# Expert work of a mixture-of-experts step regrouped from pairs of tiles to quads of tiles

## The chip, the core and the metric

The kernel runs on one core of one Trainium2 chip. The metric is device time in microseconds (us), from start to end of one execution. Engines are named as in the profile: PE (TensorE matmul), PEld (its weight load), DVE (VectorE), ACT (ScalarE), POOL (GpSimd) and SP (SyncE, which here only issues transfers). "SPq" is SP's own instruction queue.

## The reference, cut to what matters

Two layers of a hybrid backbone run on two streams of 128 tokens (256 tokens together, width 1024). Each layer is a token mixer followed by a hierarchical mixture of experts; the change touches only the second part. In numpy terms it is

```python
hid = silu(einsum('bnd,edf->bnef', h, w1)) * einsum('bnd,edf->bnef', h, w3)   # 32 experts, d=1024, f=256
out = einsum('bnef,efd->bnd', hid * gate[..., None], w2)                      # gate: 2 of 32 experts per token
```

All in float32. Each expert has three weight matrices of 1 MiB, so one layer reads 32 x 3 = 96 MiB of expert weights from HBM.

## The kernel before, in words

Everything is scheduled by hand: each engine has one program, and semaphores (`wait_ge`, `then_inc`) order them. An engine's program runs strictly in order, SP's too: a wait of SP holds every transfer written behind it.

Tokens of one expert are packed into a **tile** of 32 columns (`CAP`). Every expert has one base tile (32 tiles), and there are 16 spare tiles for experts with more than 32 tokens. The expert of a spare tile is known only at run time (`eid`); a spare tile that no expert needs has an id of 32, and its transfers are skipped by a condition on SP (they move nothing and count as landed). The matmuls of unused spare tiles are done all the same, on what lies in the ring.

Before, the unit is a **pair** of tiles: 16 base pairs and 8 spare pairs, in the order `ORDER` (line 87), which spreads the spare pairs between base pairs: positions 4, 7, 10, 13, 15, 18, 20 and 22 of 24 are spare. For a pair at position i:

- **Weights** (SP, `weights`, line 609): six transfers of 1 MiB, w1 and w3 and w2 of two experts, into `ring` for even i and `ring_b` for odd i (line 611). Two pairs' weights can lie in the chip at once. The w1 and w3 transfers wait until the up products of pair i-2 are done, w2 until its down products are (line 625). Pairs 0 and 1 are loaded before the expert stage begins (lines 637 and 640). In layer 0, after pair 3, eleven small vectors of the next layer are loaded (line 646), and POOL loads the next layer's operands once pair 1's up products are done (line 686).
- **Up products** (PE, line 1366): 32 matmul calls (64 instructions) into bank 4, the four column groups of the array taking w1 and w3 of the two experts.
- **Gate** (ACT silu, line 911; DVE, line 1793), transposes (line 1373), copy to `hidT` (line 913).
- **Down products** (PE, line 1381): 8 calls (16 instructions) into bank 5.
- **Combine** (PE, line 1341): y is split into a high and a low part (lines 915 and 1799), and 16 matmuls put it back to the tokens in banks 0 to 3. It runs one pair late, behind the next pair's up products.
- **Gather** (PE, line 1329): after the second pair of every four, 32 matmuls collect the tokens of the next four pairs, evacuated by ACT (line 906) and DVE (line 1746); the selection matrices come from `select` (lines 1733 and 1737).

After the last pair, the gated residual (line 1435) and the norm end the layer.

Of the kernel before, what the change touches and what calls it, by code (L numbers as in the profile page):

```python
# [22 lines left out]
ALU = mybir.AluOpType  # L23
# [32 lines left out]
C_ID, C_ONE, C_BLK, C_TF, C_TB, C_MF, C_MB, C_ROT, C_COS, C_SIN, C_T8, C_T4, C_SID, C_END = (  # L56
    0, 128, 256, 384, 512, 640, 768, 896, 928, 1056, 1184, 1248, 1264, 1288)
# [22 lines left out]
BASE_PAIRS = NE // 2  # L80
SPARE_TILES = 16
assert SPARE_TILES >= (2 * T - 1) // (CAP + 1)
PAIRS_E = BASE_PAIRS + SPARE_TILES // 2
SLOTS = PAIRS_E * 2 * CAP
MOST = T // CAP - 1

ORDER = [0, 1, 2, 3, 16, 4, 5, 17, 6, 7, 18, 8, 9, 19, 10, 20, 11, 12, 21, 13, 22, 14, 23, 15]
assert sorted(ORDER) == list(range(PAIRS_E))
BATCH = 4
BATCHES = PAIRS_E // BATCH  # L90
BCOLS = BATCH * 2 * CAP

Y_ORDER = (0, 2, 1, 3)


def batch_runs(b):

    runs = []
    for j, q in enumerate(sorted(ORDER[b * BATCH:(b + 1) * BATCH])):
        if runs and runs[-1][2] + runs[-1][1] == q * 2 * CAP:  # L100
            runs[-1][1] += 2 * CAP
        else:
            runs.append([j * 2 * CAP, 2 * CAP, q * 2 * CAP])
    return runs


def pair_column(i):

    b = i // BATCH
    return sorted(ORDER[b * BATCH:(b + 1) * BATCH]).index(ORDER[i]) * 2 * CAP  # L110
# [33 lines left out]
PER_SLOT = unit_loads(0, 0) + PAIRS_E // 2  # L144
# [3 lines left out]
def constants():  # L148
# [25 lines left out]
    for j, q in enumerate(ORDER):  # L174
        c[:, C_SID + j] = q * 2 * CAP + i % (2 * CAP)
# [27 lines left out]
def build(nc, a, o):  # L203

    ctx = ExitStack()
    with ctx:
# [97 lines left out]
        with ExitStack() as moe:  # L304
# [11 lines left out]
            hid = es("hid", [P, 256])  # L316
            hidT = es("hidT", [P, 2, 2 * CAP])
            gsl = es("gsl", [P, PAIRS_E, 2])
            gs = es("gs", [P, PAIRS_E])
            es("pad", [P, 2])  # L320
# [3 lines left out]
            iota = es("iota", [P, SLOTS])  # L324
# [8 lines left out]
            y_hi = es("y_hi", [P, 512], F32R)  # L333
            y_lo = es("y_lo", [P, 512], F32R)
# [31 lines left out]
        ring_b_landed = [sem(f"ring_b_landed{i}") for i in range(RING)]  # L366
# [25 lines left out]
        iota_ready = signal("iota_ready")  # L392
# [109 lines left out]
        up_psum = signal("up_psum", PAIRS_E)  # L502
        sil_ready = signal("sil_ready", PAIRS_E)
        hid_ready = signal("hid_ready", PAIRS_E)
        hidT_psum = signal("hidT_psum", PAIRS_E)
        hidT_ready = signal("hidT_ready", PAIRS_E)
        down_psum = signal("down_psum", PAIRS_E)
        yhi_ready = signal("yhi_ready", PAIRS_E)
        ylo_ready = signal("ylo_ready", PAIRS_E)
        combined = signal("combined", PAIRS_E - 1)  # L510
# [7 lines left out]
        def pair_wait(eng, l, i, slot):  # L518

            if i % 2:  # L520
                eng.wait_ge(ring_b_landed[slot], (l * (PAIRS_E // 2) + i // 2 + 1) * 16)
            else:
                ring_wait(eng, l, slot, unit_loads(l, slot) + i // 2 + 1)
# [38 lines left out]
        def _(sp):  # L562
# [11 lines left out]
            for l in range(L):  # L574
                def free(g):

                    if g >= RING:
                        sp.wait_ge(*unit_done.at(l, g - RING + 1))
                    elif l > 0:
                        sp.wait_ge(*down_psum.at(l - 1, PAIRS_E - 1))  # L580
# [28 lines left out]
                def weights(i):  # L609

                    into, landed = (ring_b, ring_b_landed) if i % 2 else (ring, ring_landed)
                    q, e, skip = ORDER[i], [0, 1], {}
                    if q < BASE_PAIRS:
                        e = [2 * q, 2 * q + 1]
                    else:
                        v = 2 * (q - BASE_PAIRS)
                        e = [sp.value_load(eid[0:1, v + x:v + x + 1], min_val=0, max_val=NE) for x in range(2)]
                    for m in (W1, W3, W2):
                        for x in range(2):
                            slot = 2 * m + x  # L620
                            if i == 0:
                                last = max(g for g in range(units(l)) if g % RING == slot)
                                sp.wait_ge(*unit_done.at(l, last + 1))
                            elif i > 1 and x == 0 and m != W3:
                                sp.wait_ge(*(down_psum if m == W2 else up_psum).at(l, i - 1))
                            name, k = ("moe_w2", 2) if m == W2 else ("moe_w1" if m == W1 else "moe_w3", KT)
                            if q < BASE_PAIRS:
                                src, skip = a[name][l, e[x]], {}
                            else:
                                src, skip = a[name][l, sp.snap(e[x] % NE)], {"cond": e[x] < NE}  # L630
                            sp.dma_start(into[:, slot, :], src.rearrange("(p k) n -> p (k n)", k=k), **skip).then_inc(landed[slot], 16)  # L631
# [5 lines left out]
                weights(1)  # L637
                for u in range(ADA_UNITS - 4, ada_units(l)):
                    ada_unit(u)
                weights(0)  # L640
                sp.wait_ge(*eid_ready.at(l, 1))
                for i in range(2, PAIRS_E):
                    weights(i)
                    if i == 3 and l + 1 < L:
                        for dst, src in vectors(l + 1):
                            sp.dma_start(dst, src).then_inc(vec_landed.sem, 16)

        @block.gpsimd
        def _(pool):
# [12 lines left out]
            for l in range(L):  # L662
# [19 lines left out]
                pool.iota(iota[:, :], pattern=[[1, SLOTS]], base=0, channel_multiplier=0,  # L682
                          allow_small_or_imprecise_dtypes=True).then_inc(iota_ready.sem, 1)
# [8 lines left out]
        def _(act):  # L692
# [46 lines left out]
            for l in range(L):  # L739
# [161 lines left out]
                def gathered(b):  # L901

                    into = (xn, hT)[b % 2]
                    for j in (0, 2):
                        act.wait_ge(*g_psum.at(l, 4 * b + j + 1))
                        act.activation(into[:, 2 * j:2 * j + 2, :].rearrange("p k t -> p (k t)"), B[6][:, :], ACT.Copy).then_inc(g_even.sem, 1)

                gathered(0)
                for i in range(PAIRS_E):
                    act.wait_ge(*up_psum.at(l, i + 1))  # L910
                    act.activation(sil[64:128, :], B[4][0:64, 0:256], ACT.Silu).then_inc(sil_ready.sem, 1)  # L911
                    act.wait_ge(*hidT_psum.at(l, i + 1))
                    act.activation(hidT[:, :, :].rearrange("p m t -> p (m t)"), B[4][:, 256:384], ACT.Copy).then_inc(hidT_ready.sem, 1)  # L913
                    act.wait_ge(*down_psum.at(l, i + 1))
                    act.activation(y_hi[:, :], B[5][:, :], ACT.Copy).then_inc(yhi_ready.sem, 1)  # L915
                    if i % BATCH == 1 and i // BATCH + 1 < BATCHES:
                        gathered(i // BATCH + 1)
# [17 lines left out]
        def _(pe):  # L935
# [52 lines left out]
            for l in range(L):  # L988
# [331 lines left out]
                def gather(b):  # L1320
# [516 lines left out]
```

## Time and profile before

| | |
|---|---|
| three runs | 1005.09, 1007.42 (median), 1007.64 us |
| profiled execution | 1007.64 us, of which the span of instructions is 1005.5 us |
| mean granted PE clock | 0.898 of full speed |
| expert stage, layer 0 (first ring transfer issued to last down products begun) | 254.28 to 516.44 us |
| expert stage, layer 1 (the same) | 736.01 to 984.14 us |

Read it as two expert stages of about a quarter of the time each, with the mixer of each layer before them. The times in the profile count from the start of the span; about 2 us of the execution lie outside it.

### The profile page before, as it was taken

To read this page: it belongs to the slowest core of one execution; us is meant where nothing else is said; L and a number is where in the kernel's file an instruction comes from. 1 tells how busy PE (TensorE), PEld (TensorE's weight loads), DVE (VectorE), ACT (ScalarE), POOL (GpSimd) and SP (SyncE) were. 2 spreads that over 40 slices of the span, in tenths; PEclk is the share of its full clock that TensorE was granted. 3 is DMA by queue.
4 is the path that set the end of the run, shared out by engine and by line. 5 is a ranking of instruction groups with operands and counts; after the bars stand their busy time and mean duration, and the time that the engine had idled before them with its cause. 6 is when DMAs were issued, how large, how long until landed. Compare 5 with 4: busy or idle time off the path is not lost.

```text
span 1005.5 us, 18531 instructions
## 1 busy us (share of the span) xinstructions
PE 793.9 (79%) x7937; PEld 531.5 (53%) x7937; DVE 479.8 (48%) x1092; ACT 264.0 (26%) x512; POOL 38.4 (4%) x50
## 2 busy tenths in 40 slices
PE   4599898995846767969877998988697778786985
PEld 3289656873523434535445974677553434353543
DVE  1257987327512333433335798933652342342434
ACT  2356315232100101111125831532221111110113
POOL 4000100000300000000000002000000000000000
PEclk9699989985977989998997997999598898897999
DMA  9944945790899989797793476529068998888881
GB/s 349 337 155 144 399 170 184 298 417 30 340 385 425 387 348 425 285 426 316 311 375 105 163 294 242 176 81 423 7 279 341 386 384 347 347 359 338 355 357 68
DMA packets 73293, 290.58 MB, mean 289 GB/s; under 512 B 8650, under 2 KB 33948, under 8 KB 47868
## 3 DMA queue, kind: packets, MB, share of 16 engines
q1 hardware_dynamic: 69174, 284.39, 72.0%
q0 software_dynamic: 1504, 3.45, 1.0%
q10 hardware_dynamic: 2534, 1.56, 0.5%
q8 instruction: 63, 1.03, 0.4%
q14 instruction: 18, 0.15, 0.0%
HBM read 382.28 MB, written 1.47 MB: 382 GB/s over the span
## 4 chain that ended last, share of the span: by engine, by line
PE 42%; DMA 30%; DVE 15%; ACT 6%; SPq 4%; issue 2%; ACTq 0%; DVEq 0%
DMA ring_b<-in_moe_w 15%; PE bank L1366 14%; DMA ring<-in_moe_w 9%; PE bank L1018 6%; PE bank L1381 4%; PE bank L1252 4%; DVE acc L1576 4%; PE bank L1329 3%; DMA ada<-in_ada_w 3%; SPq L631 3%; DMA ring<-in_ada_w 2%; PE bank L961 2%; DVE hid L1793 1%; PE bank L1294 1%; DMA ring<-in_w_in 1%
## 5 line engine op out<-in xcount | busy, mean ns | idle before, releaser
L1793 DVE SCALAR_TENSOR_TENSOR hid<-sil,gs,bank 64x256 f32<-64x256 f32 x48 | 32.7, 681 | 233.5 <-ACT sil L911 233.5
L1366 PE MATMUL bank<-ring_b,xn 128*32 128x256 f32 x768 | 58.7, 473 | 45.4 <-DMA ring_b<-in_moe_w 45.4
L911 ACT ACTIVATE sil<-bank 64x256 f32<-64x256 f32 x48 | 18.0, 376 | 276.8 <-PE bank L1366 276.8
L1366 PEld LDWEIGHTS bank<-ring_b,xn 128*32 128x32 f32 x768 | 31.5, 135 | 76.7 <-issue 68.4
L1366 PE MATMUL bank<-ring,hT 128*32 128x256 f32 x768 | 51.9, 431 | 22.7 <-DMA ring<-in_moe_w 22.7
L1799 DVE TENSOR_TENSOR y_lo<-bank,y_hi 128x512 fp32r<-128x512 f32 x48 | 33.2, 692 | 74.4 <-ACT y_hi L915 74.4
L1576 DVE SCALAR_TENSOR_TENSOR acc<-zp,convT,acc 128x256 f32<-128x256 f32 x120 | 61.8, 556 | 1.9
L1366 PE MATMUL bank<-ring_b,hT 128*32 128x256 f32 x768 | 48.6, 410 | 14.8 <-DMA ring_b<-in_moe_w 14.8
L1252 PE MATMUL bank<-mixT,ring 128*128 128x256 f32 x256 | 56.9, 381 | 2.9 <-DVE mixT L1646 1.8
L1018 PE MATMUL bank<-x_hi,win_hi 128*128 128x256 f32 x192 | 55.4, 289 | 1.7 <-DVE win_lo L1472 1.7
L1341 PE MATMUL bank<-ST,y_hi 64*128 64x256 f32 x384 | 53.0, 305 | 2.9 <-DVE y_lo L1799 2.9
L915 ACT ACTIVATE y_hi<-bank 128x512 fp32r<-128x512 f32 x48 | 28.7, 597 | 101.0 <-PE bank L1381 101.0
L1381 PE MATMUL bank<-ring,hidT 128*32 128x512 f32 x384 | 46.2, 598 | 10.5 <-ACT hidT L913 8.1
L1018 PE MATMUL bank<-x_hi,win_lo 128*128 128x256 f32 x192 | 54.3, 283 | 0.0
L1018 PE MATMUL bank<-x_lo,win_hi 128*128 128x256 f32 x192 | 54.3, 283 | 0.0
L1381 PE MATMUL bank<-ring_b,hidT 128*32 128x512 f32 x384 | 46.2, 598 | 10.1 <-ACT hidT L913 8.1
L1252 PEld LDWEIGHTS bank<-mixT,ring 128*128 128x128 f32 x256 | 48.1, 190 | 10.4 <-DVE mixT L1646 2.6
L1366 PEld LDWEIGHTS bank<-ring,hT 128*32 128x32 f32 x768 | 28.5, 124 | 47.4 <-issue 36.4
L1366 PE MATMUL bank<-ring,xn 128*32 128x256 f32 x768 | 45.5, 390 | 9.5 <-DMA ring<-in_moe_w 9.4
L1329 PE MATMUL bank<-S,h_hi 128*128 128x256 f32 x192 | 52.7, 312 | 0.0
L1341 PEld LDWEIGHTS bank<-ST,y_hi 64*128 64x128 f32 x384 | 36.9, 185 | 23.6 <-issue 18.9
L1366 PEld LDWEIGHTS bank<-ring_b,hT 128*32 128x32 f32 x768 | 29.0, 118 | 38.4 <-issue 27.2
(340 smaller groups left out, 1497.7 us busy)
## 6 DMA issues: line engine op xcount, KB each, us to landing
ring_b<-in_moe_w SPq DMA_DIRECT2D x144, 1024.0 KB
ring<-in_moe_w SPq DMA_DIRECT2D x144, 1024.0 KB
ring<-in_ada_w SPq DMA_DIRECT2D x40, 1024.0 KB
ring<-in_w_in SPq DMA_DIRECT2D x14, 1024.0 KB
ada<-in_ada_w SPq DMA_DIRECT2D x4, 2048.0 KB, 23.6
ring<-in_w_out SPq DMA_DIRECT2D x8, 1024.0 KB
wuq<-in_mla_wuq POOLq DMA_DIRECT2D x2, 768.0 KB, 9.9
ring<-in_w_in SPq DMA_DIRECT2D x2, 640.0 KB
```

Source lines behind the costliest of these rows:

```text
L631: sp.dma_start(into[:, slot, :], src.rearrange("(p k) n -> p (k n)", k=k), **skip).then_inc(landed[slot], 16)
L915: act.activation(y_hi[:, :], B[5][:, :], ACT.Copy).then_inc(yhi_ready.sem, 1)
L961: ins = pe.matmul(bank[CM * t:CM * t + CM, 0:256], condS[:, k, :], w[:, k % 2, t * 256:t * 256 + 256], start=(k == 0), stop=(k == KT - 1))
L1018: ins = pe.matmul(out, weights, moving, start=(k == 0 and j == 0), stop=(k == KT - 1 and j == 2))
L1252: ins = pe.matmul(B[WOUT_BANKS[u]][:, f * T:f * T + T], w[:, k, f * P:f * P + P], mixT[:, k, :], start=(k == 4), stop=(k == 1))
L1329: ins = pe.matmul(B[6 + j % 2][:, (k % 2) * BCOLS:(k % 2) * BCOLS + BCOLS], h_part[:, s, k, :], S[:, s, :], start=(s == 0 and h_part is h_ ...
L1341: ins = pe.matmul(B[k // 2][:, (k % 2) * T:(k % 2) * T + T], y_part[rows, (k % 4) * P:(k % 4) * P + P], ST[rows, i % 2, :], start=False, s ...
L1366: ins = pe.matmul(B[4][CAP * g:CAP * g + CAP, 0:256], tokens[:, k, c:c + CAP], w[:, g, k * 256:k * 256 + 256], start=(k == 0), stop=(k == ...
L1381: ins = pe.matmul(B[5][CAP * g:CAP * g + CAP, :], hidT[:, m, CAP * x:CAP * x + CAP], w[:, 4 + x, m * D + (g // 2) * 512:m * D + (g // 2) * ...
L1576: ins = dve.scalar_tensor_tensor(acc[:, m, :, :], src, w, acc[:, m, :, :], ALU.mult, ALU.add)
L1793: dve.scalar_tensor_tensor(hid[64:128, :].rearrange("s (m p) -> s p m", m=2), sil[64:128, :].rearrange("s (p m) -> s p m", m=2), gs[64:128 ...
L1799: dve.tensor_tensor(y_lo[:, :], B[5][:, :], y_hi[:, :].bitcast(F32), ALU.subtract).then_inc(ylo_ready.sem, 1)
```

## The change

The unit becomes a **quad** of four tiles: 8 base quads and 4 spare quads in the order 0, 1, S, 2, 3, S, 4, 5, S, 6, S, 7 (S is a spare quad). A quad's up products run as two halves p = 0, 1 of two experts each, in banks 4 and 7; its down products cover four experts at once, one half of the columns in bank 5 and one in bank 6; combine uses matmuls over all 128 rows.

The 12 MiB of ring space that held two pairs now hold one quad, in three parts: `ring_b[0:4]` for the up weights of half 0, `ring[0:4]` for those of half 1, and slots 4 and 5 of both for the down weights. Each part is refilled for the next quad when the products that read it are done. SP issues, for each quad, the 4 + 4 up transfers and the 2 + 2 down transfers, in this order. For a spare quad it walks through the same waits and conditions.

On PE, a spare quad's up products are done ahead of the down products of the quad before it. Gather is now two steps of a quarter of a batch in every quad, all through bank 6. The vectors of the next layer are loaded after quad 1, POOL's operands after quad 1's up products. The first selection uses four DVE operations a step in place of two, and one small DVE operation (`posq`) is added before it; the second selection is made before the loop. The next layer's first four input transfers wait for the last up products, the rest for the last down products.

The diff, cut to its core ("..." marks what is left out):

```diff
-ORDER = [0, 1, 2, 3, 16, 4, 5, 17, 6, 7, 18, 8, 9, 19, 10, 20, 11, 12, 21, 13, 22, 14, 23, 15]
-BATCH = 4
+QUAD = 4 * CAP
+ORDER = [0, 1, 8, 2, 3, 9, 4, 5, 10, 6, 11, 7]
+BATCHES = QUADS // 2
...
+                def ring_free(i, slot, freed):
+                    if i == 0:
+                        ...
+                    elif slot in (0, 4):
+                        sp.wait_ge(*freed)
+                def up_weights(i, p, held=None):
+                    if p == 0 and i > 0:
+                        sp.wait_ge(*up_psum.at(l, 2 * i - 1))
+                    for g in range(4):
+                        src, skip = source(("moe_w3", "moe_w1")[(g // 2) ^ p], i, 2 * p + g % 2, held)
+                        if p == 0:
+                            into, landed = ring_b, ring_b_up_landed
+                        else:
+                            ring_free(i, g, up_psum.at(l, 2 * i))
+                            into, landed = ring, ring_landed[g]
+                        sp.dma_start(into[:, g, :], src.rearrange("(p k) n -> p (k n)", k=KT), **skip).then_inc(landed, 16)
+                def down_weights(i, p, held=None):
+                    if p == 0 and i > 0:
+                        sp.wait_ge(*down_psum.at(l, 2 * i))
+                    for x in range(2):
+                        ...
-                for i in range(2, PAIRS_E):
-                    weights(i)
-                    if i == 3 and l + 1 < L:
+                for i in range(1, QUADS):
+                    ...
+                    up_weights(i, 0, held)
+                    up_weights(i, 1, held)
+                    down_weights(i, 0, held)
+                    down_weights(i, 1, held)
+                    if i == 1 and l + 1 < L:
...
-                    pool.wait_ge(*up_psum.at(l, 2))
+                    pool.wait_ge(*up_psum.at(l, 4))
...
+                for i in range(QUADS):
+                    if not spare(i):
+                        up(i)
+                    if i // 2 + 1 < BATCHES:
+                        ...
+                        gather(i // 2 + 1, 2 * (i % 2))
+                    if i > 0:
+                        combine(i - 1)
+                    if i // 2 + 1 < BATCHES:
+                        gather(i // 2 + 1, 2 * (i % 2) + 1)
+                    pe.wait_ge(*hid_ready.at(l, 2 * i + 2))
+                    for m in range(2):
+                        ins = pe.transpose(B[5][:, QUAD * m:QUAD * m + QUAD], hid[:, i % 2, m * P:m * P + P], ident)
+                    ins.then_inc(hidT_psum.sem, 1)
+                    if spare(i + 1):
+                        up(i + 1)
+                    pe.wait_ge(*hidT_ready.at(l, i + 1))
+                    down_wait(pe, l, i)
+                    for half in range(2):
+                        ...
+                        for m in range(2):
+                            for x in range(4):
+                                w = (ring_b, ring)[x // 2]
+                                ins = pe.matmul(B[5 + half][CAP * x:CAP * x + CAP, :], hidT[:, m, CAP * x:CAP * x + CAP],
+                                                w[:, 4 + x % 2, m * D + half * 512:m * D + half * 512 + 512], start=(m == 0), stop=(m == 1))
+                        ins.then_inc(down_psum.sem, 1)
```

`up(i)` waits, for each half p, until that half's four transfers have landed, and then issues the same 32 matmul calls as a pair did. `down_wait` waits until all four down transfers have landed. `down_psum` is raised once for each half, so `down_psum.at(l, 2 * i)` is reached when the down products of quads 0 to i-1 are all done.

## Rows read from the trace of the kernel before

**Rows 1.** The page: busy time of the engines, and the weight queue.

```profile
PE 793.9 (79%) x7937; PEld 531.5 (53%) x7937; DVE 479.8 (48%) x1092; ACT 264.0 (26%) x512; POOL 38.4 (4%) x50
q1 hardware_dynamic: 69174, 284.39, 72.0%
```

**Rows 2.** The page: the chain that ended last, by engine and by line.

```profile
PE 42%; DMA 30%; DVE 15%; ACT 6%; SPq 4%; issue 2%; ACTq 0%; DVEq 0%
DMA ring_b<-in_moe_w 15%; PE bank L1366 14%; DMA ring<-in_moe_w 9%; PE bank L1018 6%; PE bank L1381 4%; PE bank L1252 4%; DVE acc L1576 4%; PE bank L1329 3%; DMA ada<-in_ada_w 3%; SPq L631 3%; DMA ring<-in_ada_w 2%; PE bank L961 2%; DVE hid L1793 1%; PE bank L1294 1%; DMA ring<-in_w_in 1%
```

**Rows 3.** Windows, both expert stages: length, engines' busy us, PE clock, DMA share, GB/s.

```profile
736.01:984.14 248.13, 196.27 (x2416) 112.93 (x2417) 92.34 (x258) 35.34 (x81) 0.00 (x0) 0.92 0.87 356
254.28:516.44 262.16, 196.09 (x2417) 112.95 (x2417) 92.36 (x258) 35.34 (x81) 9.63 (x16) 0.90 0.91 371
```

**Rows 4.** DMA, layer 1's stage: GB/s in 40 slices; the queue's packets, MB, share.

```profile
GB/s 308 427 424 420 428 78 424 429 425 429 279 247 424 424 420 429 116 416 428 419 425 325 213 424 379 209 423 423 427 424 135 363 428 229 341 423 258 310 429 277
...
q1 hardware_dynamic: 12096, 88.09, 86.1%
```

**Rows 5.** DMA, layer 0's stage: SP's queue and POOL's queue.

```profile
q1 hardware_dynamic: 14742, 95.15, 89.0%
q0 software_dynamic: 752, 1.73, 1.8%
```

**Rows 6.** Waits of SP's queue in layer 1's stage: us in total, times, longest.

```profile
SPq L631 <- PE bank L1366: 126.3, 21, 13.8
SPq L631 <- PE bank L1381: 43.1, 22, 2.8
```

**Rows 7.** SP's timeline, two refills after an idle queue: start, us.

```profile
770.82 4.65 SPq L631 DMA_DIRECT2D ring_b<-in_moe_w  x6
...
805.16 4.64 SPq L631 DMA_DIRECT2D ring<-in_moe_w  x6
```

**Rows 8.** PE's timeline, up products: start, us, [wait before them].

```profile
764.57 6.19 PE L1366 MATMUL bank<-ring_b,xn 128*32 128x256 f32 x64 [5.95 <-DMA ring_b<-in_moe_w]
...
783.12 3.66 PE L1366 MATMUL bank<-ring_b,hT 128*32 128x256 f32 x64 [1.23 <-DMA ring_b<-in_moe_w]
...
799.11 5.99 PE L1366 MATMUL bank<-ring,hT 128*32 128x256 f32 x64 [3.92 <-DMA ring<-in_moe_w]
...
818.92 3.66 PE L1366 MATMUL bank<-ring,xn 128*32 128x256 f32 x64 [2.69 <-DMA ring<-in_moe_w]
...
833.73 5.75 PE L1366 MATMUL bank<-ring_b,xn 128*32 128x256 f32 x64 [7.32 <-DMA ring_b<-in_moe_w]
...
868.12 5.62 PE L1366 MATMUL bank<-ring,hT 128*32 128x256 f32 x64 [5.98 <-DMA ring<-in_moe_w]
```

**Rows 9.** PE: transposes of 128x128, gather, down products (timeline and chain in time).

```profile
708.16 3.65 PE L1300 MATMUL bank<-cst,hT 128*128 128x128 f32 x16
...
841.39 1.92 PE bank L1381 x16
843.32 4.10 PE bank L1329 x32
```

**Rows 10.** SP, line 631: duration min/median/max in ns of its ring transfers' issue.

```profile
L631 SPq DMA_DIRECT2D ring<-in_moe_w x144: 73/328/9674, 199.3 to 957.7; - x144
```

**Rows 11.** DVE's timeline, layer 1: the first and the second selection.

```profile
720.10 0.61 DVE L1733 TENSOR_SCALAR S<-iota,pos 128x256 f32<-128x256 f32 x2
720.75 0.88 DVE L1737 SCALAR_TENSOR_TENSOR S<-iota,pos,S 128x256 fp32r<-128x256 f32 x2
...
741.16 0.87 DVE L1733 TENSOR_SCALAR S<-iota,pos 128x128 f32<-128x128 f32 x4
742.07 1.14 DVE L1737 SCALAR_TENSOR_TENSOR S<-iota,pos,S 128x128 fp32r<-128x128 f32 x4
```

**Rows 12.** The chain at the end of layer 1's stage: start, us.

```profile
984.14 1.96 PE bank L1381 x16
...
988.30 4.22 DVE xT L1435 x16
```

More of the change, by code:

```diff
@@ L607, in _ @@
                     load(g % RING, 0, 256, a["w_out"][l, :, u * 256:(u + 1) * 256])
[L609 to L631, printed above, removed]
@@ new lines, in combine @@
+                def combine(i):
+                    last = i == QUADS - 1
+                    for k in range(KT):
+                        if k % 4 == 0:
+                            pe.wait_ge(*ylo_ready.at(l, 2 * i + k // 4 + 1))
+                        for y_part in (y_hi, y_lo):
+                            ins = pe.matmul(B[k // 2][:, (k % 2) * T:(k % 2) * T + T], y_part[:, k * P:k * P + P],
+                                            ST[:, i % 2, :], start=False, stop=last, skip_group_check=True)
+                        if last and k % 2:
+                            ins.then_inc(y_psum.sem, 1)
@@ L1350, in _ @@
                     pe.wait_ge(*hlo_ready.at(l, b + 1))
-                gather(0)
+                for j in range(4):
+                    gather(0, j)
                 for b in range(4):
@@ L1374, in _ @@
                     ins.then_inc(hidT_psum.sem, 1)
+                    if spare(i + 1):
+                        up(i + 1)
                     pe.wait_ge(*hidT_ready.at(l, i + 1))
[L1376 to L1382 removed]
@@ L1383, in _ @@
-                    ins.then_inc(down_psum.sem, 1)
-                    if i % BATCH == 1 and i // BATCH + 1 < BATCHES:
-                        gather(i // BATCH + 1)
-                combine(PAIRS_E - 1)
+                    down_wait(pe, l, i)
+                    for half in range(2):
+                        if half and i // 2 + 1 < BATCHES:
+                            pe.wait_ge(*g_odd.at(l, 2 * (i // 2 + 1) + i % 2 + 1))
+                        for m in range(2):
[4 more added lines that the diff above has]
+                        ins.then_inc(down_psum.sem, 1)
@@ L1388, in _ @@
+                combine(QUADS - 1)
                 feature_sums(l, 2, B[4], Y_ORDER)
@@ new lines, in _ @@
+                placed(0)
+                select(1)
+                for i in range(QUADS):
+                    if not spare(i):
+                        hidden(i)
+                    if i // 2 + 1 < BATCHES:
+                        gathered(i // 2 + 1, 2 * (i % 2) + 1)
+                        if i % 2 and i // 2 + 2 < BATCHES:
+                            select(i // 2 + 2)
+                    if i + 1 < QUADS:
+                        placed(i + 1)
+                    if spare(i + 1):
+                        hidden(i + 1)
+                    for half in range(2):
+                        dve.wait_ge(*yhi_ready.at(l, 2 * i + half + 1))
+                        dve.tensor_tensor(y_lo[:, 512 * half:512 * half + 512], B[5 + half][:, :],
+                                          y_hi[:, 512 * half:512 * half + 512].bitcast(F32), ALU.subtract).then_inc(ylo_ready.sem, 1)
```

289 lines of the change are left out of this document (154 added, 135 removed).

## The prediction

> **What bounds the kernel now.** I read the page first. PE is busy for 79% of the span and the weight queue for 72% [rows 1], so neither share names the limit. The chain that ended last does: PE has 42% and DMA 30%, and the two largest single lines are waits for expert weights and the up products of line 1366 [rows 2]. The change touches only the two expert stages, so I then read those two windows alone. Layer 1's lasts 248.1 us and layer 0's 262.2 us, with PE busy for 196 us in each and DMA at 356 and 371 GB/s on average [rows 3]. In slices the queue runs at 420 to 429 GB/s in most of the stage and falls to as little as 78 in others [rows 4]: transfers come at full rate, with holes. At 428 GB/s one 1 MiB transfer takes 2.45 us. Layer 1 moves 88.09 MB [rows 4], that is 84 transfers: 14 base pairs of six, the other two being loaded ahead and all spare pairs skipped. They need 84 x 2.45 = 205.8 us, so the queue stands still for 248.1 - 205.8 = 42.3 us. Layer 0 moves 95.15 MB on SP's queue [rows 5], 90 transfers and a little of the next layer's input: one spare pair (two experts) is live there. It needs 220.5 us; 262.2 - 220.5 = 41.7 us are left, about 4 of them for POOL's 1.73 MB of operands (at 428 GB/s) [rows 5].
>
> So each stage is **the stream of weights plus its holes**, and PE's work counts only where it makes a hole. A hole opens when SP waits for PE to free ring space: 126 us of waits for line 1366 and 43 us for line 1381 in layer 1, most of them under running transfers [rows 6]. What a refill costs once SP is released: issued at 770.82 [rows 7], its fourth transfer lets PE start at 783.12 [rows 8], 12.3 us for 9.8 us of data, so 2.5 us lost; issued at 805.16 [rows 7], 818.92 [rows 8], 13.76 us, so 4.0 lost. I take the mean, **3.2 us a refill**, and keep both ends.
>
> **The change, part by part.** The bytes stay: 84 and 90 transfers.
>
> *Base quad after base quad.* Twelve transfers take 29.4 us. A quad's PE work is two up halves of 3.66 [rows 8], half a gather (4.10 / 2), a combine of 16 full-height matmuls (like half a gather, 2.05), two transposes (3.65 / 16 x 2 = 0.45) and twice today's 1.92 of down products [rows 9]: 15.7 us. The next quad's first four transfers are released when the first up half is done, some 14 us before the queue runs dry, the other four some 4 us before. No hole. PE work that combine and transposes save lies under the stream and earns nothing.
>
> *Base quad, spare quad, base quad.* This is what counts; there are four in each layer. Set t = 0 where the last down transfer of the base quad lands. Its second up half landed four transfers earlier, at -9.8. PE then does, in its written order: that up half; a gather step, combine, a gather step (1.03 + 2.05 + 1.03 = 4.1); two transposes (0.45); both up halves of the spare quad, pulled forward (2 x 3.66 = 7.3, no wait: skipped weights count as landed); and only then the base quad's down products (2 x 1.92 = 3.84). SP, meanwhile, has walked through the spare quad's up transfers and stands at its down transfers, which wait for these down products; the next base quad's eight up transfers are queued behind that wait, and nothing else is in flight. In the kernel before a spare pair's w2 waited for products two pairs back, so it held nobody for long; the new wait reaches one quad back, and PE has 7.3 us more in front of it.
>
> The up half after its wait costs 3.66 us with the clock at its upper level. Here I choose. PE waits 4 to 6 us before that half (9.8 us between the landings, less the first half's 3.7 to 5.8). After waits of 3.92, 5.95, 5.98 and 7.32 us the same 64 instructions took 5.99, 6.19, 5.62 and 5.75 us; after 2.69 and 1.23 us they took 3.66 [rows 8]. I take 5.8, the rows nearest in waiting time, and keep 3.66 as the low end. The Trainium skill, "TensorE: Matmul & The Clock Gate", section "HAM oscillation — how this bites in real kernels", speaks for the change here: it advises larger contiguous runs of matmul work before a wait on DMA, so that the engine stays warm. By that the half would cost 3.66 and the sum would be 17 us lower.
>
> So down products end at -9.8 + 5.8 + 4.1 + 0.45 + 7.3 + 3.84 = **+11.7**. SP then skips four transfers (73 ns each at least [rows 10], with the register moves between them; 0.5 us as my estimate from that) and refills at 3.2: a hole of **15.4 us**, 61.6 us for four. What follows has no further hole: the next quad's eight up transfers run 19.6 us, longer than the 15.7 us in which PE clears the spare quad.
>
> *Layer 1.* 61.6 + 3.2 for the first refill = 64.8 us in place of 42.3: **+22.5**.
>
> *Layer 0.* The first spare quad has two live experts. Its half-0 transfers land at +9.8, PE reaches its up products there, and the last of its products and the quad's down products end at 9.8 + 5.8 + 3.66 + 3.84 = 23.1 before its two down transfers can be issued: 23.1 - 9.8 + 3.2 = 16.5, one more than the others. With POOL's operands at 4: 61.6 + 3.2 + 4 + 1 = 69.8 in place of 41.7: **+28**.
>
> *The start.* The first selection becomes four operations: 0.87 + 1.14 in place of 0.61 + 0.88 [rows 11], and `posq` about 0.2, on the path to the first gather: 0.7 us a layer, **+1.4**. The second selection lies beside quad 0's up products.
>
> *The end.* After the last transfer, down products take 3.84 in place of 1.92 and half a combine follows; the residual's 4.22 us [rows 12] can begin on the first half's banks about 1 us sooner. I take +1.1 a layer, **+2.2**, between 0 and 3.6.
>
> *What moves at no price.* The vectors (after quad 1, SP) and POOL's operands (after quad 1's up products) enter a queue that is still streaming, as now; behind POOL's wait stands nothing until the next layer. The next layer's input transfers wait for the last up and down products and still queue behind the last weights. Gather through one bank costs waits on ACT's and DVE's copies that the combine covers. If those covers failed, each would add about 1 us in a quad, ahead of the down products.
>
> Sum: 22.5 + 28 + 1.4 + 2.2 = 54 us. The rows are of an execution of 1007.64 us (span 1005.5, 2.1 around it), 0.22 above the median of the runs shown. Forecast: **1062 us**.
>
> The Trainium skill, "DMA: Bandwidth & Descriptors", section "Anatomy of one DMA", puts the fixed cost of a transfer at about 2.0 us and says that DMA engines never wait on semaphores, the issuing sequencer does. The trace agrees on the second (SP's waits); on the first the refills of rows 7 and 8 show 2.5 and 4.0. By 2.0 the sum would be 11 us lower.
>
> **The rivals.**
>
> *Full clock (chance 0.15).* The quads are long enough that the up half after the wait runs at 3.66. The hole is 13.3, eight of them 17 us less: **1045**. For it: two waits of 1.23 and 2.69 us left the clock at its upper level. Against: the waits here are longer. The page of the Trainium skill named above would have it so.
>
> *The spare stage is wholly hidden, faster (0.09).* If PE reached the base quad's down products by the time their weights land, they would end at +3.84 and the hole would be 3.84 + 0.5 + 3.2 = 7.5; eight of them save 63 us and the live one's extra 1, so **998**, since 7.5 beats what pairs lose. It decides at a hole of 15.4 - 54/8 = 8.65, when down products end at +5.0: PE would need the second up half 6.7 us earlier than I have it. For it: pulling the stage forward aims at this overlap, and PE is idle for a fifth of the stage [rows 3]. Against: the idle time lies before the landing at -9.8, and 17.7 us of listed work follow it.
>
> *Lower clock through the spare stage (0.10).* If the clock is low again within the chain, about 2.1 us more in each of eight holes: **1079**. For it: 0.90 and 0.92 of granted clock over the stages [rows 3]. Against: PE works without a pause from -9.8 to +11.7.
>
> *It nets to nothing (0.04).* Holes near 8.65, for example if SP's wait is met earlier than I read: about 1008.
>
> **How the numbers follow.** My case, holes near 15.4, has 0.62; by the refill's ends (2.5 or 4.0, nine or ten of them) it spans 1055 to 1070. The low end of the whole is the full-clock case with refills at 2.5 and nothing at the end, 1045 - 6 - 4 = 1035; the high end the low-clock case, 1080. Left out are the hidden case and the null, 0.13. A difference of 0.3%, 3 us, is about what a measurement of this kernel can tell from no change. Slower takes my case and both clock rivals, 0.87; same 0.04; faster 0.09.
>
> **What would show it.** In the DMA slices of the stages after: four broad holes a layer, each after a base quad that precedes a spare one, none between base quads; the stage of layer 1 near 271 us for the same 88.09 MB. In PE's timeline: the spare quad's up products standing between the weights' landing and the down products. In SP's waits: four long ones on the down products. Wrong if down products of those quads begin right as their last weights land, or if SP's next up transfers are issued before they end.

## The result, and the profile after

The changed kernel took **1073.75 us** (median of four runs, 1068.25 to 1075.02); the kernel before took 1007.33 beside it. The ratio is 1.065, 95% interval 1.0614 to 1.0686: slower by 66 us. The profiled execution is the fastest of the four, 1068.25 us, with a span of 1066.2 us, 60.7 more than the span of before. Its rows are used below, and they fall 5.5 us short of the median.

The page, busy time of the engines, the weight queue and the chain, to be set beside [rows 1, 2]:

```profile
PE 796.1 (75%) x7505; PEld 536.6 (50%) x7505; DVE 434.5 (41%) x934; ACT 260.1 (24%) x488; POOL 36.3 (3%) x52
...
q1 hardware_dynamic: 69174, 284.39, 67.8%
...
PE 39%; DMA 36%; DVE 13%; ACT 4%; SPq 4%; issue 2%; ACTq 0%; DVEq 0%
DMA ring<-in_moe_w 27%; PE bank L1394 13%; PE bank L1060 5%; PE bank L1445 4%; PE bank L1294 3%; DVE acc L1638 3%; SPq L639 3%; DMA ada<-in_ada_w 3%; DMA ring_b<-in_moe_w 3%; PE bank L1376 2%; DMA ring<-in_ada_w 2%; PE bank L1003 2%; PE bank L1405 1%; DMA ring<-in_w_in 1%; PE bank L1336 1%
```

PE's busy time is that of before to within 2.2 us, the bytes are the same, and DVE, ACT and POOL have less to do. The queue has a smaller share of a longer span, and waits for weights in the two rings rose from 15 + 9 = 24% of the chain to 27 + 3 = 30% of a longer one. Time was lost in standing still.

The two expert stages in windows (length, busy us of PE, PEld, DVE, ACT and POOL, PE clock, DMA share, GB/s), beside [rows 3]:

```profile
770.77:1043.67 272.90, 192.90 (x2185) 113.93 (x2177) 66.49 (x165) 32.74 (x68) 0.00 (x0) 0.88 0.79 324
251.95:548.26 296.31, 197.91 (x2184) 116.25 (x2177) 66.54 (x165) 32.75 (x68) 9.62 (x16) 0.84 0.81 328
```

Layer 1's stage is 24.8 us longer, layer 0's 34.2. Layer 0's also begins 2.3 us sooner, the stretch between the stages is 2.9 longer and the tail 1.2: 24.8 + 34.2 - 2.3 + 2.9 + 1.2 = 60.8, the whole difference of the spans but for rounding. The earlier start comes from the mixer, which the change does not touch. The same 32 matmuls there, in the chain of before and then of after (start, us):

```profile
216.06 6.27 PE bank L1294 x32
```

```profile
216.59 3.69 PE bank L1336 x32
```

The granted clock over them was 0.56 before and 1.00 after. Nothing in the change explains this, and no run shows its cause: the quad kernels run below, but for the last order, begin the stage between 250.28 and 254.29 us, with before's 254.28 at the edge of that range.

The DMA view of layer 1's stage (GB/s in 40 slices), beside [rows 4], then of layer 0's with the sum of its packets:

```profile
GB/s 318 430 423 420 258 6 78 423 429 418 423 418 421 420 423 245 2 121 421 427 423 419 423 421 419 423 201 2 131 420 424 423 423 30 4 300 425 423 423 279
```

```profile
GB/s 324 421 422 422 385 403 136 2 177 426 425 421 419 422 421 421 421 135 2 248 429 421 419 420 421 424 422 200 3 157 422 426 422 275 4 150 426 425 422 377
DMA packets 15792, 97.23 MB, mean 328 GB/s; under 512 B 2674, under 2 KB 3883, under 8 KB 4251
```

The many small dips of before are gone, base quad runs into base quad at full rate, and four broad holes stand in their place in each layer. Taken against 423 GB/s, the three slices of each hole lose 15.0, 14.5, 15.1 and 15.1 us in layer 1 (a slice is 6.82 us: (165 + 417 + 345) / 423 x 6.82 = 15.0) and 16.7, 15.5, 15.9 and 14.7 us in layer 0 (7.41 us a slice).

The chain of waits around the first of layer 1's holes (start, us, what):

```profile
794.71 4.92 PE bank L1394 x64
799.63 1.14 PE bank L1376 x8
800.77 1.91 PE bank L1405 x16
802.68 0.91 PE bank L1376 x8
803.59 0.22 PE bank L1433 x2
803.81 0.61 issue
804.42 7.11 PE bank L1394 x128
811.53 3.47 PE bank L1445 x32
...
815.64 0.34 SPq L639
...
819.24 20.20 DMA ring<-in_moe_w
...
839.68 6.35 PE bank L1394 x64
```

And SP's timeline over the same stretch (start, us), with its waits over the whole stage (us in total, times, longest):

```profile
800.09 0.96 SPq L639 DMA_DIRECT2D ring<-in_moe_w  x4
815.02 0.24 SPq L651 DMA_DIRECT2D ring_b<-in_moe_w  x2
815.35 0.24 SPq L651 DMA_DIRECT2D ring<-in_moe_w  x2
815.64 2.04 SPq L639 DMA_DIRECT2D ring_b<-in_moe_w  x4
817.73 2.01 SPq L639 DMA_DIRECT2D ring<-in_moe_w  x4
```

```profile
SPq L639 <- PE bank L1394: 91.5, 13, 10.6
SPq L651 <- PE bank L1445: 90.9, 11, 13.9
```

This is the hole as it was forecast, in the same order. PE does the second up half, gather, combine, gather, transposes, the spare quad's up products (7.11, x128) and then the down products, which end at 815.0. SP skipped the spare quad's second four up transfers at 800.09 and stands until 815.02 at four down transfers that move nothing; right behind them, at 815.64, it issues the next base quad's eight. That is one of SP's long waits on line 1445 (13.9 us at most). The first four of the eight need only `ring_b[0:4]`, which the first half of the spare up products had left at about 808. The granted clock was 0.74 of full speed from 794.71 to 799.63, so partly at the lower of its two levels, and 1.00, the upper level throughout, from 804.42 to 811.53.

### The profile page after: what moved, and what is told of

The parts are those of the page before. It is cut to its first block, busy times and chain, and to the rows that moved or that the text cites. A ratio compares the mean times of both kernels' runs of the same rounds, so it can differ in the third digit from the quotient of the medians.

```text
span 1066.2 us, 17503 instructions
## 1 busy us (share of the span) xinstructions
PE 796.1 (75%) x7505; PEld 536.6 (50%) x7505; DVE 434.5 (41%) x934; ACT 260.1 (24%) x488; POOL 36.3 (3%) x52
## 4 chain that ended last, share of the span: by engine, by line
PE 39%; DMA 36%; DVE 13%; ACT 4%; SPq 4%; issue 2%; ACTq 0%; DVEq 0%
DMA ring<-in_moe_w 27%; PE bank L1394 13%; PE bank L1060 5%; PE bank L1445 4%; PE bank L1294 3%; DVE acc L1638 3%; SPq L639 3%; DMA ada<-in_ada_w 3%; DMA ring_b<-in_moe_w 3%; PE bank L1376 2%; DMA ring<-in_ada_w 2%; PE bank L1003 2%; PE bank L1405 1%; DMA ring<-in_w_in 1%; PE bank L1336 1%
## 5 line engine op out<-in xcount | busy, mean ns | idle before, releaser
L1394 PE MATMUL bank<-ring_b,hT 128*32 128x256 f32 x768 | 60.4, 483 | 60.4 <-DMA ring_b<-in_moe_w 58.6
L1445 PE MATMUL bank<-ring_b,hidT 128*32 128x512 f32 x384 | 88.6, 603 | 12.7 <-ACT hidT L954 6.2
L1394 PE MATMUL bank<-ring,hT 128*32 128x256 f32 x768 | 60.2, 481 | 40.4 <-DMA ring<-in_moe_w 40.4
L1445 PE MATMUL bank<-ring,hidT 128*32 128x512 f32 x384 | 88.5, 603 | 0.0
L1394 PE MATMUL bank<-ring,xn 128*32 128x256 f32 x768 | 55.5, 452 | 28.4 <-DMA ring<-in_moe_w 28.4
L1394 PE MATMUL bank<-ring_b,xn 128*32 128x256 f32 x768 | 55.0, 450 | 26.2 <-DMA ring_b<-in_moe_w 24.7
L1394 PEld LDWEIGHTS bank<-ring,hT 128*32 128x32 f32 x768 | 34.8, 137 | 65.0 <-issue 58.2
L1394 PEld LDWEIGHTS bank<-ring,xn 128*32 128x32 f32 x768 | 31.7, 130 | 50.9 <-issue 41.9
L1445 PEld LDWEIGHTS bank<-ring_b,hidT 128*32 128x32 f32 x384 | 23.0, 111 | 60.6 <-issue 49.0
L1376 PEld LDWEIGHTS bank<-S,h_hi 128*128 128x128 f32 x192 | 37.7, 197 | 22.7 <-DVE y_lo L1881 14.1
```

The costliest lines, as they stand in the source:

```text
L1376: ins = pe.matmul(bank[:, (k % 2) * BCOLS:(k % 2) * BCOLS + BCOLS], h_part[:, s, k, :], S[:, s, :], start=(s == 0 and h_part is h_hi), sto ...
L1394: ins = pe.matmul(B[4 + 3 * p][CAP * g:CAP * g + CAP, 0:256], tokens[:, k, c:c + CAP], w[:, g, k * 256:k * 256 + 256], start=(k == 0), sto ...
L1445: ins = pe.matmul(B[5 + half][CAP * x:CAP * x + CAP, :], hidT[:, m, CAP * x:CAP * x + CAP], w[:, 4 + x % 2, m * D + half * 512:m * D + hal ...
```

## The experiments

Every run has the kernel before beside it, on the same chip. Its median was 1005.45 us beside experiments 1, 2, 3 and 5, 1005.91 beside 4 and 6 to 8, and 1006.45 beside 9; ratios are to these. The changed kernel itself was not run again beside them: differences to its 1073.75 us are across these sets, and between the profiled executions, of which the changed kernel's is its fastest, they come out 2 to 5 us smaller.

**1. SP's order alone.** SP issues the next base quad's up transfers ahead of the spare quad's down transfers:

```diff
-                    up_weights(i, 0, held)
-                    up_weights(i, 1, held)
+                    if spare(i) or not spare(i - 1):
+                        up_weights(i, 0, held)
+                        up_weights(i, 1, held)
+                    if spare(i):
+                        up_weights(i + 1, 0)
+                        up_weights(i + 1, 1)
                     down_weights(i, 0, held)
```

> One change to the quad kernel: SP issues the eight up transfers of the base quad behind a spare quad before it stands at the spare quad's down transfers. My theory (SP's order holds the queue): the refill is released by the spare quad's first up half, about 7.5 us sooner at each of eight spare quads (in layer 1 at about 808.0 in place of 815.6), so about 60 us less: 1010 to 1018 us, and holes of about 7 us in place of 14. Rival (one quad of ring is simply too little, whatever order SP issues in): no change, 1070 to 1076 us.

1022.12 us (1018.48 to 1023.64), ratio 1.0164, 1.0131 to 1.0197: **52 us back** (47 between the profiled executions), though 4 us above the range. SP's timeline of this kernel, at the same hole:

```profile
778.41 0.96 SPq L639 DMA_DIRECT2D ring<-in_moe_w  x4
786.46 2.04 SPq L639 DMA_DIRECT2D ring_b<-in_moe_w  x4
789.91 2.11 SPq L639 DMA_DIRECT2D ring<-in_moe_w  x4
```

The wait between 778.41 and the next live transfer is 8.05 us where it was 15.55, and ends with the first half of the spare quad's up products. Layer 1's stage is 248.50 us by its window, as long as before's 248.13 [rows 3]; layer 0's is 274.20, 22 less than in the change and 12 more than before. So the larger part of the loss is not PE's work as such but its place ahead of a wait in SP's single file. The gain fell short of 60 us in both layers: the holes of layer 1 are 8.0 to 9.1 us by its slices, not 7. In layer 0 the live spare quad pays for the new order as well. Its own down transfers now stand behind eight up transfers, and PE waits 14.84 us before its down products at 335.08; the trace names no releaser for that wait, and the down transfers are what they need.

**2. The pulled stage alone.** The spare quad's up products go back behind the previous quad's down products, on PE, ACT and DVE; SP's order stays that of the change:

```diff
-                    if not spare(i):
-                        up(i)
+                    up(i)
...
-                    if spare(i + 1):
-                        up(i + 1)
```

> One change to the quad kernel: a spare quad's up products stand in their place again, behind the down products of the quad before (PE, ACT and DVE), SP's order as in the quad kernel. My theory: the down products end 7.1 us sooner, but the next base quad's first up transfers then wait for the spare quad's first up half behind them, so only about 4 us are gained at each of seven spare quads and about 12 at the live one: 1030 to 1045 us, and SP's long waits move from the down products to the up products. Rival (the hole is PE's whole work of a spare quad, in whichever order): no change, 1070 to 1076 us. Rival (the pulled stage alone is at fault): eight times 7.1, so 1015 to 1020 us.

1035.68 us (1031.90 to 1038.49), ratio 1.0311, 1.0282 to 1.0340: inside the range. The chain of this kernel at the same hole:

```profile
781.20 3.64 PE bank L1439 x32
784.84 6.95 PE bank L1391 x128
791.80 0.38 SPq L639
```

The down products now run first (3.64) and SP passes the spare quad's down transfers at 784.90, but the next live transfers still wait until the first half of the spare up products is done: SP issues them from 788.35. So only the second half, some 3.5 us, leaves the path of each hole. Layer 1's stage is 258.76 us, 14.1 shorter than in the change, and 4 x 3.5 = 14. Layer 0's is 272.2 from its first issue at 252.57, 24 shorter: there the live quad's down transfers no longer wait for its own up products (issued at 290.49, where the change issued them at 313.88). Pulling the stage forward therefore costs 38 us in the change as it stands (36 between the profiled executions), and undoing it is worth less than reordering SP.

**3 and 4. The clock.** PE is given matmuls of zeros into bank 7 between a base quad's two up halves, while it would wait; first 12 of them, then 20:

```diff
+                        if p and i > 0 and not spare(i):
+                            pe.wait_ge(*hid_ready.at(l, 2 * i))
+                            for _ in range(20):
+                                pe.matmul(B[7][:, :], zero[:, 0:P], zero[:, :], start=True, stop=True, skip_group_check=True)
                         up_wait(pe, l, i, p)
```

> One addition to the quad kernel: in every base quad but the first, twelve matmuls of zeros into bank 7 (overwritten afterwards) stand on PE between the two up halves, to fill the wait. Clock theory: the second half then takes 3.66 in place of about 5.3 us, which is ahead of the down products before each spare quad, so 1.5 us at each of eight: 1058 to 1065 us. Rival (the clock costs nothing here, since the landings set the holes): 1070 to 1076 us.

12 zeros: 1065.09 us (1061.69 to 1068.52), ratio 1.0589, 1.0551 to 1.0627, just above the upper end of the range; four of seven second halves in layer 1 still took 5.2 to 6.4 us.

> The quad kernel with twenty matmuls of zeros between the up halves (twelve in the earlier run, where the clock still fell in most quads because some 4 us of waiting were left behind them). Clock theory: now most second halves take 3.66 us and 10 to 14 us are gained: 1058 to 1063 us. Rival (the earlier run's gain was chance): 1070 to 1076 us.

20 zeros: 1060.55 us (1059.31 to 1065.38), ratio 1.0558, 1.0501 to 1.0615. PE's timeline of the run with 20 zeros (start, us, [wait before]):

```profile
823.55 6.56 PE L1398 MATMUL bank<-ring_b,hT 128*32 128x256 f32 x64 [4.75 <-DMA ring_b<-in_moe_w]
830.04 4.49 PE L1390 MATMUL bank<-zero 128*128 128x512 bf16 x20
834.46 3.66 PE L1398 MATMUL bank<-ring,hT 128*32 128x256 f32 x64
```

The first half, after a wait of 4.75 us, took 6.56; the second, after the zeros, 3.66. Six of layer 1's seven second halves took 3.66, and the seventh, which still waited 3.38 us after its zeros, 5.35; in the change none took 3.66. The granted clock was 0.54 over the first half shown and 1.00 over the second. The clock on this path is worth 1073.75 - 1060.55 = 13 us by the medians, and 9 between the profiled executions, whose two stages are 3.7 and 5.8 us shorter.

**5. No spare quads.** The order is 0 to 7 with nothing between; the kernel leaves out the work of all spare tiles, and with it the transfers of the live ones in layer 0:

```diff
-QUADS = BASE_QUADS + SPARE_TILES // 4
-
-ORDER = [0, 1, 8, 2, 3, 9, 4, 5, 10, 6, 11, 7]
+QUADS = BASE_QUADS
+
+ORDER = [0, 1, 2, 3, 4, 5, 6, 7]
```

> The quad kernel without its four spare quads (the work of tokens beyond 32 of an expert is left out, and in layer 0 the six transfers of the live spare tiles with it). My theory: the base quads alone have no holes, so each expert stage is 84 transfers of 2.45 us, a first refill of 3 to 4 us and, in layer 0, 4 us of operands: about 210 and 214 us; 925 to 935 us in all. Rival (the ring of one quad makes holes between base quads too, of 2 us and more): over 945 us.

933.28 us in one run. The DMA view of layer 1's stage of this kernel (GB/s in 40 slices):

```profile
GB/s 302 420 429 420 414 420 429 426 415 417 426 424 417 417 423 427 420 417 415 429 426 417 414 426 427 415 418 421 430 420 418 414 427 418 420 418 426 421 421 207
```

There is no hole at all; the stage lasts 213.95 us for the same 84 transfers. So base quads alone keep the queue full, and each of the four spare quads costs (272.90 - 213.95) / 4 = 14.7 us in the change.

**6 to 8. Can the spare stage be hidden?** `early` adds to experiment 1 a new place for the pulled stage (transposes and spare up products right behind the base quad's up products, ahead of gather and combine), and an order with the spare quads at odd positions:

```diff
-ORDER = [0, 1, 8, 2, 3, 9, 4, 5, 10, 6, 11, 7]
+ORDER = [0, 1, 2, 8, 3, 9, 4, 10, 5, 11, 6, 7]
...
                     if not spare(i):
                         up(i)
+                    if spare(i + 1):
+                        pe.wait_ge(*ylo_ready.at(l, 2 * i))
+                        transposed()
+                        up(i + 1)
...
```

> Two changes beyond SP's order of the earlier run: the spare quads stand at odd positions (0, 1, 2, S, 3, S, 4, S, 5, S, 6, 7), and PE does the transposes and the spare quad's up products right behind the base quad's, before gather and combine. My theory (the hole ends when the spare quad's first up half does, plus one refill): that half ends at -9.8 + 5.5 + 1.6 + 0.4 + 3.6 = +1.3 us, so holes of about 4.7 us in place of 7 or 8: 975 to 990 us, faster than both kernels. Rival (the refill itself, not its release, is the dear part): 1005 to 1020 us.

1001.30 us (996.62 to 1005.83, ten runs), ratio **0.9956**, 0.9927 to 0.9985; run again later, 1002.29, ratio 0.9964, 0.9944 to 0.9983. It beats both kernels, by some 4 us the one before, but by less than expected. How much of this is the new place and how much the new order was not run apart. Layer 1's stage of this kernel, as a window, then the DMA view of the same stretch, and the chain in its middle:

```profile
741.26:974.89 233.63, 182.63 (x2184) 108.66 (x2177) 65.67 (x165) 32.36 (x68) 0.00 (x0) 0.91 0.93 378
```

```profile
GB/s 304 426 425 422 422 421 419 424 419 419 219 293 425 426 297 323 393 220 404 428 391 330 394 292 422 424 321 408 324 363 428 421 318 414 426 424 421 424 421 241
```

```profile
828.52 6.95 PE bank L1398 x128
...
837.13 7.04 PE bank L1398 x128
...
863.60 6.95 PE bank L1398 x128
```

The stage is 14.5 us shorter than before's, and no slice falls below 219. (Layer 0's, 267.55 by its window, is 5.4 longer than before's, so only part of that shows in the time.) But in the middle the chain holds PE, DVE and ACT and no transfer. What PE waits for from 828.4 to 942.9 (us in total, times, longest):

```profile
PE bank L1380 <- DVE y_lo L1890: 5.9, 3, 2.0
PE bank L1428 <- DVE hid L1870: 3.9, 3, 1.3
PE bank L1454 <- ACT hidT L958: 1.4, 3, 0.5
```

There is no wait for weights. From one base quad's up products to the next it is 35.1 us here (828.52 to 863.60) and 33.6 and 33.5 in the two rounds after it, against 12 x 2.45 = 29.4 us of transfers. **PE's row of work in its written order, with its waits for DVE and ACT, is the bound** where base and spare quads alternate; the waits are 11.2 of the 114.5 us. The expectation had counted holes and not that row.

Two variants followed. `early_mid` splits the eight up transfers around the spare quad's down transfers, so that those of the live spare quad come four transfers sooner:

```diff
+                    if spare(i):
+                        up_weights(i, 0, held)
+                        up_weights(i, 1, held)
+                        up_weights(i + 1, 0)
+                        down_weights(i, 0, held)
+                        down_weights(i, 1, held)
+                        up_weights(i + 1, 1)
+                        continue
...
```

> As the run before, but SP issues the next base quad's second four up transfers behind the spare quad's down transfers, not ahead of them. My theory: only the live spare quad in layer 0 gains, since its down transfers then come four transfers sooner (9.8 us): 966 to 980 us. If SP's wait on the base quad's down products is met too late, four holes a layer come back and it is slower than the run before.

1001.63 us (997.62 to 1003.79), ratio 0.9959, 0.9933 to 0.9984: the total is unchanged, but not its parts. Layer 0's stage is 262.49 us, 5.1 shorter than in `early`, as the theory had it, though by less: a wait of 11.3 us that PE had there in `early` before down products is gone. Layer 1's is 237.74, 4.1 longer; there the second four up transfers stand behind a wait again. So this run does not decide whether PE or the refill is the limit. `early_mid_warm` adds the 20 zeros of experiment 4:

> As the run before, with twenty matmuls of zeros into bank 7 between the two up halves of every base quad but the first. Clock theory: the second half takes 3.66 in place of about 5.3 us, 1.6 us at each of eight spare quads: 955 to 968 us. Rival (no effect of the clock on the holes): as the run before; if the zeros run past the landing, up to 10 us more.

1020.28 us (1016.01 to 1021.21), ratio 1.0133, 1.0078 to 1.0187. The zeros, in the groups of PE's instructions from 740 to 990 us (busy us, mean ns):

```profile
L1399 PE MATMUL bank<-zero 128*128 128x512 bf16 x140 | 31.4, 380 | 0.0
```

As much work was added in `warm20` (31.4 us in layer 1 there too), where it gained 9 to 13 us; here it costs 19 against `early_mid`. In the alternating stretch of `early_mid` the second up halves took 3.64 to 3.66 us without zeros, so there was nothing to gain, and a round from base quad to base quad took 35.2 us on average there and 38.7 with zeros: of the 4.49 us of zeros in a round 3.4 show in its length. PE has little slack in these stretches.

**9. Another order.** If PE is the bound in an unbroken alternation, breaking it up might let PE catch up (beside the order, one wait gets a guard for the first position):

```diff
-ORDER = [0, 1, 2, 8, 3, 9, 4, 10, 5, 11, 6, 7]
+ORDER = [0, 8, 1, 9, 2, 3, 4, 10, 5, 11, 6, 7]
```

> The early version with the four spare quads at positions 1, 3, 7 and 9 in place of 3, 5, 7 and 9, nothing else changed (position 1 lies beside the first quads' loading). Theory: in the early version PE is the bound where base and spare quads alternate without a break (35 us of PE work against 29.4 us of transfers for such a pair, no wait of PE for 115 us in layer 1), so breaking the row of four into two and two, the first of which begins while PE still waits for the first loaded quads, lets PE catch up: 985 to 996 us. Rival: what is left in the early version is not PE's load but the refill after each spare quad and the clock, wherever they stand: 999 to 1004. Other rival: a spare quad at position 1, whose experts are live in layer 0, delays the first loaded base quad there by its own transfers and opens a hole at the start: over 1005.

> The early version unchanged, on the same chip as the spread one: 997 to 1005 us by every theory, so that the two are compared side by side.

1015.95 us (1009.76 to 1017.26), ratio 1.0080, 1.0053 to 1.0108, against 1002.29 for `early` beside it: 14 us the wrong way. SP's timeline of `spread` at the start of layer 1's stage:

```profile
750.45 0.98 SPq L639 DMA_DIRECT2D ring_b<-in_moe_w  x4
753.87 0.96 SPq L639 DMA_DIRECT2D ring<-in_moe_w  x4
758.69 2.74 SPq L639 DMA_DIRECT2D ring_b<-in_moe_w  x4
```

Issues of 0.98 us are skipped ones. The first live transfer leaves at 758.69, 12.4 us after the stage's first up products (746.30); in `early` it leaves 3.8 us after them (741.26, 737.51). A spare quad at position 1 therefore holds the very first refill, 8.6 us in layer 1, behind its up products: the third of the named outcomes by its time (over 1005), but in layer 1, where its experts are not live, as well as in layer 0. The expectation's "no wait of PE for 115 us" holds for weights alone, as the 11.2 us above show. Whether PE would catch up in another order of four spare quads, or with those waits for DVE and ACT shortened, was not tried.

## Why the prediction was right, and where it was off

The direction, the cause and most of the size held: 54 us forecast and 66 measured, 1062 against 1073.75. That lies within 1035 to 1080, but 4 us above the 1055 to 1070 of the main case, in which the execution that the rows are from, 1068.25, still lies.

- *Base after base: no hole.* Right; slices at 418 to 430 GB/s between the holes.
- *The hole, 15.4 us.* Right: 14.5 to 15.1 by slices in layer 1, 14.7 to 16.7 in layer 0. Term by term in the chain quoted above: the second up half 4.92 (5.8 forecast), gather, combine and gather 3.96 (4.1), transposes and the wait for their copy 0.83 (0.45), spare up products 7.11 (7.3), down products 3.47 (3.84): 20.3 against 21.5. SP's skipping took 0.62 (0.5). The refill by the measure of the prediction, from its issue at 815.64 to PE's start on the fourth transfer:

```profile
828.04 5.32 PE L1394 MATMUL bank<-ring_b,hT 128*32 128x256 f32 x64 [3.23 <-DMA ring_b<-in_moe_w]
```

  That is 12.4 us, so 2.6 lost; the seven refills behind skipped spare quads lost 2.6 to 4.0, 3.2 on average, which is the term as it stands. Over all eight transfers it was more: the last landed at 839.44, 23.8 us for 19.6 of data, 4.2 lost. With 4.2 the terms of this hole give 15.3, and its slices 15.0. The fixed 2.0 us of the Trainium skill, "DMA: Bandwidth & Descriptors", section "Anatomy of one DMA — SWDGE (gpsimd) path", which states it for transfers that GpSimd issues, lies below all seven.
- *The second up half at 5.8.* The choice was right. In the eight chains it took 4.92, 5.08, 5.35 and 5.15 us in layer 1, and 6.51, 6.03, 5.95 and 5.86 in layer 0, 5.6 on average, never 3.66. So the full-clock rival fell. The advice of the Trainium skill, "TensorE: Matmul & The Clock Gate", section "HAM oscillation — how this bites in real kernels", to do more matmuls before a wait on DMA, did not help the change here: the larger run of matmuls is split by the wait for its own second weights. Where PE was kept busy across that wait the half did cost 3.66; the whole was worth 9 to 13 us, where the rival was priced at 17.
- *The live quad, one us more.* 16.7 by slices against 16.5 forecast. The spare up products took 9.51 us there (5.8 + 3.66 forecast) behind a wait of 14.06; in the seven other chains they took 7.04 to 7.11, so the rival of a low clock through the spare stage fell too.
- *Layer 1, +22.5; layer 0, +28.* Measured +24.8 and +34.2. The holes sum to 59.7 and 62.8 us, against 61.6 and 62.6 forecast. **What was mis-sized is the rest of the stage**: I replaced before's whole 42 us of idle time by the new holes, but part of that 42 was never holes. Transfers between the holes run at 423 GB/s (420 to 429 in [rows 4], of which I had taken nearly the best), 2.48 us each and not 2.45, which is 84 x 0.03 = 2.5 us in layer 1 and 2.7 in layer 0; and the last slice of layer 1's stage, in which the queue runs out before the last down products start, loses 2.3 us after and 2.1 before [rows 4]. These 4.8 us of layer 1 stay whatever the holes do, and belonged in the new sum; a first refill that lost 1.7 us by the first slice in place of 3.2, and holes 1.9 smaller, took 3.4 of them back. The queues also moved bytes that the sum left out: 88.41 MB in layer 1, where 84 transfers are 88.09, so 0.8 us; in layer 0 97.23 MB, 1.1 more than 90 transfers and POOL's operands, so 2.7 us. With the last slice of layer 0 (0.8 us) and the two at 385 and 403 GB/s (1.0), and its first refill 1.5 smaller as well, both stages are placed to within 0.2 us.
- *The start, +1.4, the end, +2.2.* Right for the start, low for the end. The selection, on DVE in layer 1, beside [rows 11]:

```profile
754.33 0.20 DVE L1808 TENSOR_TENSOR posq<-pos,cst 128x48 f32<-128x48 f32 x1
754.57 0.88 DVE L1795 TENSOR_SCALAR S<-row,posq 128x128 f32<-128x128 f32 x4
755.48 1.14 DVE L1799 SCALAR_TENSOR_TENSOR S<-row,posq,S 128x128 fp32r<-128x128 f32 x4
```

  These are the three durations that were summed, and PE begins the first gather 0.76 us later behind the work before it in each layer. In the chain at the end of layer 0's stage and of layer 1's, beside [rows 12]:

```profile
548.26 5.29 PE bank L1445 x32
...
554.90 4.14 DVE xT L1497 x16
...
1043.67 3.67 PE bank L1445 x32
...
1048.69 4.14 DVE xT L1497 x16
```

  From the last down products to the residual it is 5.02 us in layer 1 where it was 4.16, so +0.9 against +1.1. In layer 0 the down products ran at a granted clock of 0.69 and it is 6.64 where it was 4.16 (516.44 to 520.60): +2.5, so 3.3 in all, within the 0 to 3.6 that was named. The 2.3 us by which layer 0's stage began sooner were no term of the sum; that they lower the time is luck as far as the runs show.
- *The rival of a hidden stage (998).* It fell for the reason given: the spare stage stands behind the landing. Its own point of decision was nearly reached by other means: with SP reordered layer 1 matches before, and with the stage placed earlier as well the kernel is faster. What the rival lacked is that PE's row of work, with its waits for DVE and ACT, then becomes the bound.

The 5.5 us between the profiled execution and the median of its kernel are not explained by any row; the four runs of after span 7 us.

## What to carry to other kernels

Before giving a queue's program order to transfers that may be skipped, ask what their waits hold: a transfer that moves nothing still holds everything written behind it, here for some 15 us at a spare quad (800.09 to 815.02). When work is pulled forward on one engine, look for the release that the work behind it was to give, and put that release first. And when holes are traded for others, subtract from the idle time of before what was never a hole, and add up the work per unit on every engine with its waits for the other engines: that row is the floor that remains when the holes are closed.

## What the runs showed of the hardware that was not expected

What an emptied queue loses goes on growing behind the fourth transfer: from issue to PE's start, the four refills behind spare quads of layer 1 lost 2.6 to 4.0 us by the fourth and 4.1 to 4.4 by the eighth, where [rows 7, 8] gave 2.5 and 4.0 by the fourth. And idle matmuls pay only by whether PE waits: the same 20 zeros (4.49 us in a base quad) took 9 to 13 us off the changed kernel and put 19 us on `early_mid`, though in both the up products behind them in layer 1 took 3.66 us but for one.
